# Attention with the values as the stationary side, and probabilities divided before they are turned

## The chip, the cores and the metric

The kernel runs on one core of a Trainium2 chip. The metric is device time in microseconds of one execution. A core has TensorE (PE in the profile, its weight loads PEld), VectorE (DVE), ScalarE (ACT), GpSimd (POOL) and SyncE (SP, which issues most DMAs). Each runs its own list of instructions in order; they meet at semaphores.

## The reference

One inference step of a two-layer decoder in float32: a prompt of 1024 tokens and a group of 8 x 4 sample tokens. Layer 0 mixes tokens by a gated linear recurrence, layer 1 by sliding-window attention. Each layer also attends to a memory of 256 rows with 4 heads, and is followed by a gated feed-forward part. What the change touches is this, for the memory and for the window (the sample tokens have code of their own):

```
s = jnp.einsum('blhd,bmhd->bhlm', q, mk) * MEM_HEAD_DIM ** -0.5
p = jax.nn.softmax(s, axis=-1)
mo = jnp.einsum('bhlm,bmhd->blhd', p, mv)

s = jnp.einsum('bnqkgd,bnskd->bnkgqs', qb, kk) * SW_HEAD_DIM ** -0.5
p = sink_softmax(jnp.where(mask, s, NEG), sinks)    # p / (sum + exp(sink - max))
o = jnp.einsum('bnkgqs,bnskd->bnqkgd', p, vv)
```

Heads are 64 wide. A prompt token of the window attention sees 256 positions: its own block of 128 and the one before.

## The kernel before

Attention of the prompt is done in five **pairs**. Pair 0 (layer 0) and pair 1 (layer 1) are memory attention of four heads; pairs 2 to 4 are the window attention of four heads each. A pair is a loop of 19 **steps** and 16 **rounds**; a round is one head (`h2` says which of two that share 128 partitions) times two tiles of 128 queries (`i`). Rounds are spread over steps as a pipeline, and every engine runs its own copy of the loop: in step s

- PE makes the scores of rounds s and s+1 (`both_scores`, L1855, even steps), turns the probabilities of round s-2 (`prompt_turn`, L1866, four 128x128 transposes into bank `B_PT`), multiplies turned probabilities of round s-3 by the values (`prompt_rows`, L1881) into rows of queries by 64 columns of bank `B_RO`, and in even steps turns the divided rows of two rounds (`prompt_out`, L1889) into features by queries in the other half of the same bank;
- DVE divides the rows of round s-3 (`prompt_rows`, `attn_rows`), takes sum and reciprocal of round s-2 (`prompt_rinv`, L1273), the maximum of round s (`prompt_max`; with the mask for the window, L1249), and in even steps the low part of the output (`prompt_lo`);
- ACT copies the turned probabilities out of PSUM (`prompt_turn`, L649), runs exp of round s-1 (`prompt_exp`, L741), and in even steps writes the high part of the output (`prompt_hi`).

Nearly all elementwise DVE operations go through helpers, and so have line L1151 (`tt`) or L1154 (`stt`); ACT's copies have L649. They are told apart by their tiles.

The 32 sample rows take part in the same steps (transposes of cached keys L1901, scores L1912, a turn in step 15, values L1946 in step 17). Between its own parts PE runs **filling work**, given by `fill(s, 0)` and `fill(s, 1)`. For a window pair these are, in steps 1 to 9, two output groups per step (`out_group`, L1699: six matmuls of 512 columns that add the attention output of the pair before, through the output weights, into banks 6 and 7), later the projections for the next pair (L1662). DVE adds each output group to `x` (`add_group`, called by `second(s, 0)` and `second(s, 1)`); the order of DVE's step is

```
first(s)
prompt_rows(ROUNDS * p + s - 3)
prompt_rinv(ROUNDS * p + s - 2, g is not None)
prompt_max(ROUNDS * p + s, ...)
second(s, 0)
prompt_lo(p, (s - 4) // 2)      # even steps
second(s, 1)
```

`first(s)` carries gains and reciprocals of queries and keys at a few steps. Weights are split into a high and a low part, `w_hi` by ACT (L621) and `w_lo` by GpSimd (L625), and PE waits for them before it uses them.

## Time and profile before

| what | us |
|---|---|
| median of 3 runs | 2969.16 |
| lowest and highest run | 2966.54, 2975.88 |
| profiled execution, its own time | 2965.9 |
| its span | 2964.1 |
| PE busy in the span | 2766.7 |
| DVE, ACT, POOL busy | 1600.8, 784.3, 854.9 |
| granted TensorE clock, mean over the span | 0.956 |

The profile is of one execution. Start times in it count from the span's start. A row's busy time is how long its instructions ran; the idle time behind it is what the engine stood still ahead of them, with the instruction that ended the wait. TensorE's granted clock is 1.00 at 2.4 GHz and about 0.5 at 1.2 GHz. Matmuls are pipelined: the start of the next group says more of their rate than their own duration.

### The profile page before, as it was taken

Reading aid. Unit: us, or ns where it says so; the run is one execution under the profiler, and the core shown is the slowest. Engines: PE = TensorE matmul, PEld = TensorE weight load, DVE = VectorE, ACT = ScalarE, POOL = GpSimd, SP = SyncE. Lnnn points to the kernel's source line nnn. Section 1 sums busy time; section 2 is a strip of 40 time slices with the busy share of each in tenths; the row PEclk is TensorE's granted clock in tenths of the full one; section 3 lists DMA queues with packets and bytes.
Section 4 is the critical chain, followed back from the end, with each engine's and each line's share of the span. In section 5 each row is a group of like instructions: output and inputs, shape, how many; then the busy total and the mean of one; then the engine's idle time right before and its main releaser. Section 6 shows DMA issues by size and latency. Waiting matters only on the chain.

```text
span 2964.1 us, 43118 instructions
## 1 busy us (share of the span) xinstructions
PE 2766.7 (93%) x16162; PEld 2507.6 (85%) x16162; DVE 1600.8 (54%) x2717; ACT 784.3 (26%) x1404; POOL 854.9 (29%) x522
## 2 busy tenths in 40 slices
PE   5899999999799999999998788998889999999998
PEld 5678888988599999999987677777779999999997
DVE  4234444344646666666665323444555666666665
ACT  4431222112422222122223422443432221222220
POOL 5003322233333433333424000001044333334330
PEclk8989999999799999999999979898889999999999
DMA  4121011110121211111122020101012111111211
...
DMA packets 186039, 135.51 MB, mean 46 GB/s; under 512 B 19617, under 2 KB 175457, under 8 KB 185889
## 3 DMA queue, kind: packets, MB, share of 16 engines
...
## 4 chain that ended last, share of the span: by engine, by line
PE 81%; PEld 6%; DVE 5%; ACT 3%; issue 3%; POOL 2%; PEldq 1%; DMA 0%; ACTq 0%; SPq 0%; DVEq 0%
PE ps L1662 45%; PE ps L1720 13%; PE ps L1699 7%; PEld ps L1662 3%; PE ps L1881 2%; PEld ps L2003 2%; PE ps L1688 1%; POOL w_lo L625 1%; PE ps L1855 1%; PE ps L1866 1%; PE ps L1946 1%; PE ps L1912 1%; DVE x L1154 1%; DVE normed_gained L1151 1%; ACT w_hi L621 1%
## 5 line engine op out<-in xcount | busy, mean ns | idle before, releaser
L1151 DVE TENSOR_TENSOR x<-x,ps 128x512 f32<-128x512 f32 (+1 forms) x1086 | 705.0, 683 | 451.9 <-PE ps L1720 371.1
L1662 PE MATMUL ps<-hT_hi,w_hi 128*128 128x352 f32 x2976 | 678.7, 331 | 20.4 <-POOL w_lo L625 18.6
L625 POOL TENSOR_TENSOR w_lo<-w_raw,w_hi 128x1024 fp32r<-128x1024 f32 x150 | 366.6, 2463 | 1082.8 <-ACT w_hi L621 910.4
L1662 PE MATMUL ps<-hT_lo,w_hi 128*128 128x352 f32 x2976 | 672.7, 328 | 0.0
L1662 PE MATMUL ps<-hT_hi,w_lo 128*128 128x352 f32 x2976 | 666.9, 326 | 0.0
L1662 PEld LDWEIGHTS ps<-hT_hi,w_lo 128*128 128x128 f32 x2976 | 532.8, 190 | 57.5 <-issue 0.7
L1662 PEld LDWEIGHTS ps<-hT_hi,w_hi 128*128 128x128 f32 x2976 | 513.9, 192 | 23.9 <-issue 13.1
L1662 PEld LDWEIGHTS ps<-hT_lo,w_hi 128*128 128x128 f32 x2976 | 516.9, 191 | 3.4 <-issue 1.9
L1720 PE MATMUL ps<-w_pair_hi,m_hi_lo 128*128 128x512 f32 x1120 | 350.0, 394 | 0.0
L1076 POOL TENSOR_TENSOR w_pair_lo<-w_pair_sum,w_pair_hi 128x512 fp32r<-128x512 f32 x100 | 128.6, 1295 | 435.3 <-ACT w_pair_hi L649 435.3
L1699 PE MATMUL ps<-w_hi,m_hi_lo 128*128 128x512 f32 (+1 forms) x688 | 232.2, 420 | 12.6 <-POOL w_lo L625 8.8
L1720 PE MATMUL ps<-w_pair_lo,m_hi_lo 128*128 128x512 f32 x560 | 219.8, 392 | 0.0
L649 ACT ACTIVATE m_hi_lo<-x_pair_sum 128x512 fp32r<-128x512 f32 x100 | 62.6, 633 | 554.3 <-PE ps L1720 322.0
L1720 PEld LDWEIGHTS ps<-w_pair_hi,m_hi_lo 128*128 128x128 f32 x1120 | 195.4, 188 | 0.0
L1699 PEld LDWEIGHTS ps<-w_hi,m_hi_lo 128*128 128x128 f32 (+1 forms) x688 | 119.9, 188 | 53.0 <-DVE x L1154 13.5
L1076 POOL TENSOR_TENSOR w_pair_lo<-w_pair_raw,w_pair_hi 128x512 fp32r<-128x512 f32 x40 | 51.2, 1300 | 311.7 <-ACT w_pair_hi L649 311.7
L1699 PE MATMUL ps<-w_lo,m_hi_lo 128*128 128x512 f32 (+1 forms) x344 | 139.8, 407 | 0.0
L1070 POOL TENSOR_TENSOR w_pair_sum<-w_pair_raw 128x512 f32<-128x512 f32 x100 | 127.0, 1299 | 0.0
L1720 PEld LDWEIGHTS ps<-w_pair_lo,m_hi_lo 128*128 128x128 f32 x560 | 105.1, 188 | 24.5
L621 ACT ACTIVATE w_hi<-w_raw 128x1024 fp32r<-128x1024 f32 x62 | 64.2, 1052 | 201.5 <-PEq L1679 174.5
L821 ACT ACTIVATE w_hi<-w_raw 128x1024 fp32r<-128x1024 f32 x88 | 88.1, 1048 | 110.5 <-DVE gated L1151 110.0
L1154 DVE SCALAR_TENSOR_TENSOR x<-ps,hg_row_rstd,x 128x512 f32<-128x512 f32 (+1 forms) x108 | 79.2, 747 | 63.9 <-issue 32.0
...
## 6 DMA issues: line engine op xcount, KB each, us to landing
...
```

Of the source, the lines that this page charges most:

```text
L621: nc.scalar.activation(slot(0, s), raw[:, raw_slot(j), :], ACT.Copy).then_inc(w_hi, 1)
L625: nc.gpsimd.tensor_tensor(slot(1, s), raw[:, z, :], slot(0, s).bitcast(F32), ALU.subtract).then_inc(w_lo, 1)
L649: nc.scalar.activation(out, in_, fn, **kw).then_inc(steps.sem, 1)
L821: nc.scalar.activation(slot(0, (ODD if odd else EVEN)[z]), raw[:, z, :], ACT.Copy).then_inc(w_hi, 1)
L1070: nc.gpsimd.tensor_tensor(ysum[:, Y_BUF[p], :], y_block(*a), y_block(*b), ALU.add if sign > 0 else ALU.subtract).then_inc(yP.sem, 1)
L1076: nc.gpsimd.tensor_tensor(ycomb[1][:, RING[p], :], y_source(p), ycomb[0][:, RING[p], :].bitcast(F32), ALU.subtract).then_inc(yP.sem, 1)
L1151: return V_.tensor_tensor(out, a, b, op)
L1154: return V_.scalar_tensor_tensor(out=out, in0=a, scalar=s, in1=b, op0=op0, op1=op1)
L1662: return mmul(ps[:, b0 + g, 0:TW], slot(a, s)[:, P * k:P * k + P], hT[b][:, k, TW * g:TW * g + TW], start=m < 3, stop=m >= 69)
L1699: ins = mmul(ps[0:rows(i), b0 + n, :], m_rows(b, p, i), slot(a, s)[:, 512 * n:512 * n + 512], start=q == 0, stop=q == len(steps) - 1)
L1720: ins = mmul(ps[:, b, :], xcomb[v][RING[p]][:, P * j:P * j + P], ycomb[a][:, RING[p], :], start=q == 0, stop=q == 2)
L1881: ins = mmul(ps[:, B_RO, P * h2 + 64 * i:P * h2 + 64 * i + 64], probT[:, 256 * c + P * i:256 * c + P * i + P], rhs, start=c == cs[0], stop ...
```

## The change

The rows of queries by columns, their division and their turn go away. The values become the stationary operand: for a pair of rounds (both `h2`) the new `prompt_feats` multiplies values (128 positions by 64 columns) with turned probabilities (128 positions by 128 queries), `h2` 0 into partitions 0 to 63 and `h2` 1 into partitions 64 to 127 of bank `B_RO`, and the result is already features by queries. It needs both rounds' turned probabilities, so there are two buffers `probT`; the second lies where the memory's key rows lay, and ACT waits once in pairs 0 and 1 until these are stored. The division moves ahead of the turn: `prompt_norm` multiplies the probabilities in SBUF by the reciprocal of their sum, and PE's turn waits for it (`vN`) in place of exp.

```diff
--- before.py
+++ after.py
@@ -255,9 +255,8 @@
 
         sq = at("head_squares", 9472, T)
         prob = at("prob", 13696, 2 * 512)[:, :].rearrange("p (a n) -> p a n", a=2)
-        probT = at("probT", 17792, 512)
+        probT = [at("probT0", 17792, 512), at("probT1", 21280, 512)]
         sq2 = at("head_squares2", 13696, T)
-        orow = at("attn_rows", 19840, 2 * P)[:, :].rearrange("p (i c) -> p i c", i=2)
         st = at("attn_round_stats", 20864, 4 * 10)
         HS = at("q_row_rstd", 21024, 8 * NPT)
         SR = at("q_sample_rstd", 23328, TS)
@@ -327,13 +326,13 @@
                       Steps(sem("head_norm_vec"), ["n"]))
 
 
-        aSC, aPT, aPV, aOT = (Steps(sem("scores_pe"), ["sc"]), Steps(sem("probT_pe"), ["pt"]),
-                              Steps(sem("attn_rows_pe"), ["pv"]), Steps(sem("attn_turn_pe"), ["ot"]))
+        aSC, aPT, aPV = (Steps(sem("scores_pe"), ["sc"]), Steps(sem("probT_pe"), ["pt"]),
+                         Steps(sem("attn_feats_pe"), ["pv"]))
         aE, aSK, aC = (Steps(sem("exp_act"), ["exp"]), Steps(sem("sink_act"), ["sink"]),
                        Steps(sem("probT_act"), ["pt"]))
-        vM, vS, vD, vR, vO = (Steps(sem("max_vec"), ["max", "neg"]), Steps(sem("scaled_max_vec"), ["max"]),
+        vM, vS, vD, vR, vN = (Steps(sem("max_vec"), ["max", "neg"]), Steps(sem("scaled_max_vec"), ["max"]),
                               Steps(sem("den_vec"), ["den"]), Steps(sem("rinv_vec"), ["rinv"]),
-                              Steps(sem("attn_rows_vec"), ["o"]))
+                              Steps(sem("prob_vec"), ["p"]))
 
 
         sT = Steps(sem("sample_pe"), ["kt0"] + [x for b in range(1, NB) for x in (f"sc{b - 1}", f"kt{b}")]
@@ -734,7 +733,7 @@
 
                     wait(act, aPT, r - 2, "pt")
                 if r >= 4:
-                    wait(act, vO, r - 4, "o")
+                    wait(act, vN, r - 4, "p")
                 for i in range(2):
                     buf = prob[:, r % 2, 256 * i:256 * i + 256]
                     src = ps[:, B_SC + r % 2, 256 * i:256 * i + 256] if sink is None else buf
@@ -747,17 +746,20 @@
 
             def prompt_turn(r):
                 wait(act, aPT, r, "pt")
-                if r >= 1:
-                    wait(act, aPV, r - 1, "pv")
-                A(probT[:, :], ps[:, B_PT, :], ACT.Copy, aC, r, "pt")
+                if r >= 2:
+                    wait(act, aPV, r // 2 - 1, "pv")
+                if r in (1, ROUNDS + 1):
+
+                    act.wait_ge(stored, 16 * (2 if r == 1 else NS0 + 2))
+                A(probT[r % 2][:, :], ps[:, B_PT, :], ACT.Copy, aC, r, "pt")
 
             def prompt_hi(p, k):
 
-                wait(act, aOT, 8 * p + k, "ot")
+                wait(act, aPV, 8 * p + k, "pv")
                 if p >= 2:
                     act.wait_ge(out_ready, OUTG * (OUT0[1] + p - 2) + 4 * (k % 4) + 4)
                 half, q = k // 4, k % 4
-                A(m_hi[:, half, 256 * q:256 * q + 256], ps[:, B_RO, 256:512], ACT.Copy, oA, p, f"{k}")
+                A(m_hi[:, half, 256 * q:256 * q + 256], ps[:, B_RO, 0:256], ACT.Copy, oA, p, f"{k}")
 
             def sample_turn(p, b, n):
                 wait(act, sT, p, f"kt{b}")
@@ -1272,21 +1274,17 @@
                     wait(dve, vD, r - 2 * ROUNDS, "den")
                 V_.reciprocal(st[:, c + 8:c + 10], den).then_inc(vR.sem, 1)
 
-            def prompt_rows(r):
-                c, h2 = 10 * (r % 4), r % 2
-                wait(dve, aPV, r, "pv")
-                if r >= 2:
-
-                    wait(dve, aOT, r // 2 - 1, "ot")
+            def prompt_norm(r):
+                c = 10 * (r % 4)
                 wait(dve, vR, r, "rinv")
-                tt(orow[:, :, 64 * h2:64 * h2 + 64], ps[:, B_RO, P * h2:P * h2 + P].rearrange("p (i d) -> p i d", i=2),
-                   st[:, c + 8:c + 10].unsqueeze(2).to_broadcast([P, 2, HD])).then_inc(vO.sem, 1)
+                pr = prob[:, r % 2, :].rearrange("p (i m) -> p i m", i=2)
+                tt(pr, pr, st[:, c + 8:c + 10].unsqueeze(2).to_broadcast([P, 2, 256])).then_inc(vN.sem, 1)
 
             def prompt_lo(p, k):
                 half, q = k // 4, k % 4
                 wait(dve, oA, p, f"{k}")
                 dst = slice(256 * q, 256 * q + 256)
-                tt(m_lo_p[:, half, dst], ps[:, B_RO, 256:512], m_hi[:, half, dst].bitcast(F32),
+                tt(m_lo_p[:, half, dst], ps[:, B_RO, 0:256], m_hi[:, half, dst].bitcast(F32),
                    ALU.subtract).then_inc(oV.sem, 1)
 
             def sample_blocks():
@@ -1343,10 +1341,9 @@
                         sample_lo(p)
                     if s == S_SSC + NB + 1:
                         sample_scale(p, g)
-                    if 3 <= s < ROUNDS + 3:
-                        prompt_rows(ROUNDS * p + s - 3)
                     if 2 <= s < ROUNDS + 2:
                         prompt_rinv(ROUNDS * p + s - 2, g is not None)
+                        prompt_norm(ROUNDS * p + s - 2)
                     if s < ROUNDS:
                         half, _, h2 = at_round(s)
                         prompt_max(ROUNDS * p + s, None if g is None else 3 * (2 * half + h2) + g)
@@ -1858,7 +1855,7 @@
                             ins.then_inc(aSC.sem, 1)
 
             def prompt_turn(r):
-                wait(pe, aE, r, "exp")
+                wait(pe, vN, r, "p")
                 if r >= 1:
                     wait(pe, aC, r - 1, "pt")
                 for i in range(2):
@@ -1867,27 +1864,24 @@
                                                   prob[:, r % 2, 256 * i + P * c:256 * i + P * c + P], ident)
                 ins.then_inc(aPT.sem, 1)
 
-            def prompt_rows(r, window):
-                half, q, h2 = at_round(r)
-                wait(pe, aC, r, "pt")
-                if r >= 1:
-                    wait(pe, vO, r - 1, "o")
+            def prompt_feats(p, k, window):
+
+                half, q, _ = at_round(2 * k)
+                wait(pe, aC, ROUNDS * p + 2 * k + 1, "pt")
+                if k:
+                    wait(pe, oV, p, f"{k - 1}")
+                elif p > 2:
+                    wait(pe, oV, p - 1, "7")
                 for i in range(2):
-                    t = 2 * q + i
-                    cs = [c for c in range(2) if not window or t + c > 0]
+                    tile = 2 * q + i
+                    cs = [c for c in range(2) if not window or tile + c > 0]
                     for c in cs:
-                        hc = slice(P * half + 64 * h2, P * half + 64 * h2 + 64)
-                        rhs = vwin[:, t - 1 + c, hc] if window else vmem[:, c, hc]
-                        ins = mmul(ps[:, B_RO, P * h2 + 64 * i:P * h2 + 64 * i + 64],
-                                   probT[:, 256 * c + P * i:256 * c + P * i + P], rhs,
-                                   start=c == cs[0], stop=c == 1)
+                        for h2 in range(2):
+                            hc = slice(P * half + 64 * h2, P * half + 64 * h2 + 64)
+                            v = vwin[:, tile - 1 + c, hc] if window else vmem[:, c, hc]
+                            ins = mmul(ps[64 * h2:64 * h2 + 64, B_RO, P * i:P * i + P], v,
+                                       probT[h2][:, 256 * c + P * i:256 * c + P * i + P], start=c == cs[0], stop=c == 1)
                 ins.then_inc(aPV.sem, 1)
-
-            def prompt_out(r):
-                wait(pe, vO, r, "o")
-                for i in range(2):
-                    ins = nc.tensor.transpose(ps[:, B_RO, 256 + P * i:256 + P * i + P], orow[:, i, :], ident)
-                ins.then_inc(aOT.sem, 1)
 
             def sample_keys(p, b, n):
 
@@ -1952,12 +1946,8 @@
 
                 for s in range(STEPS):
                     r = ROUNDS * p + s
-                    if 3 <= s < ROUNDS + 3:
-                        if s == 3 and p > 2:
-                            wait(pe, oV, p - 1, "7")
-                        if s >= 5:
-                            wait(pe, oV, p, f"{(s - 5) // 2}")
-                        prompt_rows(r - 3, window)
+                    if s >= 4 and s % 2 == 0:
+                        prompt_feats(p, (s - 4) // 2, window)
                     if 2 <= s < ROUNDS + 2:
                         if S_KT + 1 <= s < S_KT + NB + 1:
                             wait(pe, sA, p, f"kt{s - S_KT - 1}")
@@ -1977,8 +1967,6 @@
                         sample_turn(p, window)
                     if s == S_SPV:
                         sample_rows_mm(p, window)
-                    if s >= 4 and s % 2 == 0:
-                        prompt_out(r - 3)
                     fill(s, 1)
 
             def hgrn_head(h, j):
```

DVE's list, in a window pair: from the last addition of one step to the masked maximum of the next (`x` is the residual, `prob` the probabilities, `attn_round_stats` the sums and reciprocals). Before:

```order
L1151 TENSOR_TENSOR x<-x,ps 128x512 [waits x_added,out_ready]
L1151 TENSOR_TENSOR attn_rows<-ps,attn_round_stats 128x2x64 [waits rinv_vec,attn_turn_pe,attn_rows_pe]
L1151 TENSOR_TENSOR attn_round_stats<-attn_round_stats 128x2 [waits sink_act,exp_act]
L1273 RECIPROCAL attn_round_stats<-attn_round_stats 128x2 [waits den_vec]
L1249 ISA prob,attn_round_stats<-ps,consts 128x256 [waits probT_pe,scores_pe]
```

And in the changed kernel:

```order
L1153 TENSOR_TENSOR x<-x,ps 128x512 [waits x_added,out_ready]
L1153 TENSOR_TENSOR attn_round_stats<-attn_round_stats 128x2 [waits sink_act,exp_act]
L1275 RECIPROCAL attn_round_stats<-attn_round_stats 128x2 [waits den_vec]
L1153 TENSOR_TENSOR prob<-prob,attn_round_stats 128x512 [waits rinv_vec]
L1251 ISA prob,attn_round_stats<-ps,consts 128x256 [waits probT_pe,scores_pe]
```

The 128x2x64 scaling of the rows is gone, and a 128x512 multiplication of the probabilities stands behind the reciprocal.

PE's list at the start of an odd step and then of an even step of the same pair (`probT` turned probabilities, `v_window` the values, `k_window` the keys, `m_hi_lo` the attention output of the pair before). Before:

```order
L1699 MATMUL ps<-w_lo,m_hi_lo 128x512
L1881 MATMUL ps<-v_window,probT 128x64 [waits attn_rows_vec,probT_act,pair_out_vec]
L1881 MATMUL ps<-v_window,probT 128x64 x3
L1866 MATMUL ps<-consts,prob 128x128 [waits probT_act,exp_act,sample_act]
L1866 MATMUL ps<-consts,prob 128x128 x3
L1699 MATMUL ps<-w_hi,m_hi_lo 128x512 [waits x_added]
```

In the changed kernel, odd step:

```order
L1696 MATMUL ps<-w_lo,m_hi_lo 128x512
L1863 MATMUL ps<-consts,prob 128x128 [waits probT_act,prob_vec,sample_act]
L1863 MATMUL ps<-consts,prob 128x128 x3
L1696 MATMUL ps<-w_hi,m_hi_lo 128x512 [waits x_added]
L1696 MATMUL ps<-w_hi,m_hi_lo 128x512
```

In the changed kernel, even step:

```order
L1882 MATMUL ps<-probT_68,v_window 64x128 [waits pair_out_vec,probT_act]
L1882 MATMUL ps<-probT_69,v_window 64x128
L1882 MATMUL ps<-probT_68,v_window 64x128
L1882 MATMUL ps<-probT_69,v_window 64x128
L1863 MATMUL ps<-consts,prob 128x128 [waits probT_act,prob_vec,sample_act]
L1863 MATMUL ps<-consts,prob 128x128 x3
L1852 MATMUL ps<-k_window,q_heads 128x256 [waits max_vec]
```

The values' matmuls left the odd step and come in the even one, eight together; the turn waits for `prob_vec`, the new multiplication, where it waited for `exp_act`.

## Rows read from the trace of the kernel before

**Rows 1.** The page, part 4: the chain that ended last, by engine.
```profile
PE 81%; PEld 6%; DVE 5%; ACT 3%; issue 3%; POOL 2%; PEldq 1%; DMA 0%; ACTq 0%; SPq 0%; DVEq 0%
```
**Rows 2.** Table by stretches (start:end, length, busy times, clock, DMA), second window pair.
```profile
1930.00:2040.00 110.00, 99.72 (x609) 84.33 (x610) 54.61 (x187) 49.53 (x130) 9.41 (x4) 0.89 0.12 35
```
**Rows 3.** Waits ahead of the values' matmuls, L1881: idle us, times.
```profile
  DVE m_hi_lo L1151: 34.5, 36
```
**Rows 4.** In order of time (start, duration, engine, operation), pair 3, steps 1 and 2.
```profile
1949.94 0.60 PE L1866 MATMUL ps<-consts,prob 128*128 128x128 f32 x4
1950.14 0.69 DVE L1151 TENSOR_TENSOR x<-x,ps 128x512 f32<-128x512 f32 x1 [1.76 <-PE ps L1699]
1950.74 0.15 DVE L1151 TENSOR_TENSOR attn_round_stats<-attn_round_stats 128x2 f32<-128x2 f32 x1
1950.93 0.17 DVE L1273 RECIPROCAL attn_round_stats<-attn_round_stats 128x2 f32<-128x2 f32 x1
```
**Rows 5.** Groups of DVE by form, 90 to 2160 us: busy, mean ns, idle before.
```profile
L1151 DVE TENSOR_TENSOR x_pair_sum<-gated 128x512 f32<-128x512 f32 x50 | 33.5, 687 | 2.4
L1151 DVE TENSOR_TENSOR m_hi_lo<-gated,m_hi_lo 128x512 fp32r<-128x512 f32 x20 | 30.2, 1512 | 7.8 <-ACT m_hi_lo L649 7.8
L1151 DVE TENSOR_TENSOR m_hi_lo<-ps,m_hi_lo 128x256 fp32r<-128x256 f32 x40 | 17.0, 424 | 53.0 <-ACT m_hi_lo L649 52.8
```
**Rows 6.** In order of time, PE, pair 3, start of step 5.
```profile
1965.89 1.00 PE L1881 MATMUL ps<-v_window,probT 128*128 128x64 f32 x8
1966.73 0.61 PE L1866 MATMUL ps<-consts,prob 128*128 128x128 f32 x4
1967.09 0.71 PE L1699 MATMUL ps<-w_hi,m_hi_lo 128*128 128x512 f32 x2
```
**Rows 7.** In order of time, pair 3, step 3.
```profile
1957.06 0.61 PE L1866 MATMUL ps<-consts,prob 128*128 128x128 f32 x4
...
1957.55 0.19 DVE L1151 TENSOR_TENSOR q_heads<-q_heads,q_sample_rstd 128x32 f32<-128x32 f32 x1
```
**Rows 8.** In order of time, PE, pair 3, step 14.
```profile
2025.75 0.44 PE L1889 MATMUL ps<-consts,attn_rows 128*128 128x128 f32 x2 [2.49 <-DVE attn_rows L1151]
```
**Rows 9.** In order of time, pair 0, steps 4 and 5.
```profile
112.87 1.13 PE L1855 MATMUL ps<-k_mem,q_heads 64*128 64x256 f32 x8 [1.23 <-ACT prob L741]
...
115.53 0.42 DVE L1151 TENSOR_TENSOR m_hi_lo<-ps,m_hi_lo 128x256 fp32r<-128x256 f32 x1 [0.64 <-ACT m_hi_lo L649]
116.01 1.10 PE L1881 MATMUL ps<-v_mem,probT 128*128 128x64 f32 x8 [0.40 <-DVE m_hi_lo L1151]
```
**Rows 10.** In order of time, pair 1, steps 8 and 12.
```profile
1674.60 0.61 PE L1866 MATMUL ps<-consts,prob 128*128 128x128 f32 x4
1674.61 1.32 DVE L1220 TENSOR_SCALAR k_window<-ps,params 128x1056 f32<-128x1056 f32 x1 [3.45 <-ACT head_squares L649]
...
1695.34 6.75 DVE L1224 RECIPROCAL head_squares<-head_squares 128x1056 f32<-128x1056 f32 x1
...
1698.62 0.66 PE L1866 MATMUL ps<-consts,prob 128*128 128x128 f32 x4 [1.51 <-ACT k_cacheT L649]
...
1702.12 1.26 DVE L1151 TENSOR_TENSOR k_window<-k_window,head_squares 128x1056 f32<-128x1056 f32 x1
```
**Rows 11.** In order of time, PE, pair 3, step 6.
```profile
1971.71 0.61 PE L1866 MATMUL ps<-consts,prob 128*128 128x128 f32 x4
1972.25 1.13 PE L1855 MATMUL ps<-k_window,q_heads 64*128 64x256 f32 x8
1973.31 0.74 PE L1699 MATMUL ps<-w_hi,m_hi_lo 128*128 128x512 f32 x2
```
**Rows 12.** In order of time, pair 4, step 11.
```profile
2116.20 4.68 POOL L625 TENSOR_TENSOR w_lo<-w_raw,w_hi 128x1024 fp32r<-128x1024 f32 x2 [54.74 <-ACT w_hi L621]
...
2116.82 1.76 DVE L1151 TENSOR_TENSOR attn_round_stats<-attn_round_stats 128x2 f32<-128x2 f32 x1
```
**Rows 13.** Table by stretches, pair 0 and end of pair 4.
```profile
148.00:152.00 4.00, 2.13 (x20) 1.92 (x20) 0.36 (x2) 2.54 (x8) 0.00 (x0) 1.00 0.00 0
2123.00:2130.00 7.00, 4.71 (x34) 3.59 (x34) 4.89 (x26) 4.87 (x16) 0.00 (x0) 1.00 0.20 61
2130.00:2155.00 25.00, 20.37 (x88) 18.26 (x89) 4.99 (x23) 6.52 (x18) 0.00 (x0) 0.51 0.00 1
```

## The prediction

> **What bounds the kernel now.** I read the page first: TensorE is busy 93% of the span, and the chain of work that ended last is PE for 81% of it [rows 1]. So a microsecond put on or taken off TensorE's path counts in full unless it falls into a wait. The change touches only the five attention pairs: two against the memory (pair 0 near 95 to 200 us, pair 1 near 1636 to 1740 us) and three window pairs (1821 to 2154 us). The table by stretches has PE busy 99.7 of 110 us in the second window pair [rows 2]: its idle time is where waits can be won, its busy time where matmuls can be won. The list of one line's waits then says what the old arrangement cost: before the probability-times-value matmuls (L1881) PE sat idle 34.5 us in all, 36 times, for the low-part eviction m_hi_lo [rows 3]. That wait exists because the turned output is made in the middle of an even step and its bank is needed at the start of the next. In the new code the bank is written every second step only, so this wait goes. I then read single steps in order of time, because the change adds a wait at the start of each step.
>
> **The new wait in window pairs, steps 2 to 10.** In the order, DVE's program of a step is: sums and reciprocal of the round two back, the new `prob` multiplication, then the masked maximum, then two additions into x. The second addition of the step before waits for PE's last output group of that step. So the new multiplication stands behind an addition that starts only when PE has finished everything of the step before, and the turn of the next step now waits for it. The kernel before lets the turn run as soon as exp is done.
>
> The length of this chain comes out of two views. PE's turn at 1949.94 starts as the group ends; the addition starts at 1950.14 (0.20 later), the next DVE instruction at 1950.74 (0.60), the reciprocal at 1950.93 (0.19) [rows 4]. The multiplication can start 0.20 behind that. Its own price is not in the trace: it is 128x512, both operands in SBUF. The nearest row is `x_pair_sum<-gated` 128x512, 687 ns; an upper one is `m_hi_lo<-gated`, also 128x512, at 1512 ns, a lower one `m_hi_lo<-ps`, half the size, at 424 ns; I take 0.69, the row of the same size, operands and output type [rows 5]. The ends would change each of the 27 steps by +0.82 or -0.27 us; the upper one is a mean over operations beside GpSimd, which works only 9.4 of the 110 us of rows 2, so I give it a third of its weight: -7 to +7 us. To reach PE takes 0.06 us: an eviction that starts at 115.53 and takes 0.42 lets PE go at 116.01 [rows 9]. So the turn starts 0.20+0.60+0.19+0.20+0.69+0.06 = 1.94 us after the group ends.
>
> Against it stands what left the place. At step 5 of the second window pair the values' matmuls start at 1965.89 and the turn at 1966.73: 0.84 us [rows 6]. On odd steps they are gone; on even steps the new matmuls of two rounds lie inside the 1.94 us. So steps 3 to 10 cost 1.94 - 0.84 = 1.10 us each and step 2, which had no such matmuls, 1.94 us. Per window pair 1.94 + 8 x 1.10 = 10.7 us, for three 32.2 us. Step 3 of the second and third pair is worse: there the query scaling ends at 1957.74 [rows 7], behind it come sums, reciprocal and multiplication (0.38 + 0.69), so the turn moves from 1957.06 to about 1959.1, 2.0 instead of 1.1: +1.9 us for the two. The removed turns of the output give back about 0.25 us each at steps 4, 6 and 8: -2.3 us. Sum here: +31.8 us.
>
> **Window pairs, steps 11 to 18.** Behind step 10 the first two pairs wait for w_lo anyway, so the removed m_hi_lo wait of step 11 gives nothing. At step 14 DVE has the gain of the next queries and a sample operation first; PE's output turn already waits 2.49 us there, until 2025.75 [rows 8]. Now the turn of round 12 and the scores wait for the same and the multiplication: +2.1 us, twice. What is saved is the matmuls and output turns outside the waits, about 2.1 us per pair. So 0 for these two. The last pair has no filling work: the chain copy, exp, sink, sums, multiplication is about 0.9 us longer per step, but each even step lost 1 to 2 us to the bank before; I take +1. Window pairs together: +33 us.
>
> **Memory pairs.** Here no addition stands ahead. Turn, copy, two exps and the next scores follow on one another, and PE idles 1.23 us for the exp ahead of the scores at 112.87 [rows 9]. At the start of the next step it idles 0.40 us more for the bank. At the first steps the multiplication enters this ring twice: +1.8 us. From step 4 on PE reaches the turn 0.8 us earlier on odd steps (no values' matmuls, no wait for the bank) and the ring pulls in by up to 0.8 us per two steps. I count -3 us for pair 0 with its end, where output turn and DVE scaling go. Pair 1 has two long DVE operations ahead of the multiplication: the key gain at step 8, which ends 1.3 us after the turn of that step was made (+2) and, at step 12, a reciprocal of 6.75 us and a product that ends near 1703.4; PE made its turn at 1698.62 and did not care [rows 10]. Now it cannot before 1704.4: +5.7 us, of which most stays, since the next round was only held by 1 us before. Pair 1: +5 us. Memory pairs: +2 us.
>
> **The matmuls themselves.** Two rounds are eight matmuls of two passes each before and after; before the passes move 64 columns past 128, now 128 past 64. One round took 0.84 us, two 1.68 us [rows 6]. If two column halves run beside each other as the two row halves of the scores do (8 passes of 256 columns in 1.06 us, 1972.25 to 1973.31; one after another, at the turns' 0.36 us for four of 128 columns, they would need 1.4 us) [rows 11], two rounds take about 0.9 to 1.3 us; if not, 16 passes at 0.09 to 0.11, 1.4 to 1.8 us. I take 1.2 us plus edges of 0.18. That is a gain of 0.1 to 0.2 us where PE is the bound, which is rounding. The other end costs 0.6 us at some 13 of the 40 places: +8 us; the good end gains 5.
> On the edges: from the turn to the scores 0.54 us pass (1971.71 to 1972.25) where turn to output group takes 0.36 (1966.73 to 1967.09) [rows 6, 11]. The Trainium skill, "TensorEngine Tiling (Array Packing)", section Key Properties, says that changing the tiling mode drains TensorE; the 0.18 us agrees. By that rule 40 groups have two such edges, 14 us, of which those in steps 4 to 10 vanish in the new wait; the sum would be some 4 us more.
>
> **GpSimd beside it.** A two-element DVE operation issued at 2116.82 took 1.76 us while GpSimd's w_lo split ran from 2116.20 [rows 12]. The new multiplication reads SBUF twice in the same way. Splits run mostly in steps 11 to 15, some eight in the window pairs; at the worst each holds one multiplication for 1.5 us: 0 to +12 us; I take 0, as there PE mostly waits for that very split.
> The Trainium skill, "SBUF — State Buffer", section SBUF: two separate sides, calls this an exclusive lock for a whole instruction; the row agrees. By that rule a multiplication that starts first would also hold the split back by 0.7 us, and w_lo is waited for there: 4 us more.
>
> **Other edits.** The new wait of ACT for stored rows (probT1 lies on k_mem_rows) costs nothing: SP issues that store ahead of the last loads before the pair, and the copy of round 1 comes in step 3. DVE's small `attn_rows` operations go where DVE is not the bound.
>
> **Sum.** +33 +2 = +35 us on the profiled execution's 2965.9 us (span 2964.1): 3001 us. The median of the runs is 2969.2, 3 us higher, and the runs reach from 2966.5 to 2975.9, so up to 3004 us is the same forecast. Its own range is 2990 to 3014.
>
> **Rivals.**
> 1. The clock falls. TensorE had 0.51 of its clock (the 1.2 GHz level) in 2130 to 2155 us, behind a stretch at 1.00 (2.4 GHz) in which it was busy 4.71 of 7 us [rows 13]. With 1.94 us idle in each step of 5 to 6 us the window pairs come near that share; against it, 148 to 152 us was busy 2.13 of 4 us and kept 1.00 [rows 13]. A step holds about 4 us of PE work; at the lower clock it takes some 3 us more. If 7 of the 27 steps fall: +20 us, 3021 us. Chance 0.22.
> 2. The column halves run one after another: +8 us, and more in pair 0: 3010 us. Chance 0.12.
> 3. The other side: the chain is shorter than I think, as DVE's queue has already run past the additions, or additions start earlier. Then the gains stand alone: 34.5 us of bank waits, of which perhaps half was path, 9 us of output turns and up to 13 us of paired matmuls: -30 us, 2936 us. It decides at one point: whether the turn in steps 3 to 10 starts more than 0.84 us behind the last output group. For it speaks only the large idle sum of rows 3; against it the order and the release of the addition by PE in rows 4. Chance 0.07.
> 4. The stall is there, but the memory pairs and the late steps win 25 us by the freed bank: 2976 us or less, about no change. Chance 0.11.
>
> **How the numbers follow.** The forecast has 0.48. The range reaches from rival 4 to behind rival 1 and takes in the GpSimd bound: 2976 to 3028 us. A change under 0.3%, 9 us, cannot be told from none here. Slower by more than that: forecast, rivals 1 and 2 and a third of rival 4, 0.86; the same 0.07; faster 0.07.
>
> **What would show it.** PE's idle time ahead of the turn should be led by the DVE multiplication of `prob`, some 40 us in all; the turn in step 5 should start 1.9 us behind the last output group; the multiplication should take 0.69 us; the wait for m_hi_lo ahead of the values' matmuls should be gone; 16 passes of them should take 0.9 to 1.3 us; the granted clock in the window pairs should stay near 0.88. A turn that starts at once would make the forecast wrong, and a clock of 0.7 there would make it too low.

## The result and the profile after

The changed kernel is slower, and by more than twice what was forecast: 3045.9 us (3045.0 to 3049.7, 4 runs) against 2967.9 us (2964.9 to 2975.9, 4 runs) of the kernel before in the same session, a ratio of 1.0256 (95% interval 1.0233 to 1.0279). The forecast was 3001 us with a range to 3028. The profiled execution took 3049.7 us, span 3047.9, which is 83.8 more than the 2964.1 of before.

Where TensorE waits now is in the list of groups of PE alone (line, operation, operands, count, busy us and mean ns, idle us ahead of it and who ended most of it):

```profile
L1863 PE MATMUL ps<-consts,prob 128*128 128x128 f32 x320 | 57.5, 308 | 99.4 <-issue 57.7 <-DVE prob L1153 41.7
L1882 PE MATMUL ps<-probT,v_window 128*64 128x128 f32 x360 | 29.8, 315 | 2.0 <-issue 1.3 <-ACT probT L648 0.7
L1882 PE MATMUL ps<-probT,v_mem 128*64 128x128 f32 x256 | 19.4, 298 | 0.8 <-issue 0.8
```

The turn (L1863) has 99.4 us of idle time ahead of it. In the same list of the kernel before it had 2.7:

```profile
L1881 PE MATMUL ps<-v_window,probT 128*128 128x64 f32 x360 | 54.0, 299 | 9.7 <-DVE m_hi_lo L1151 7.6 <-issue 1.3 <-ACT probT L649 0.7
L1866 PE MATMUL ps<-consts,prob 128*128 128x128 f32 x320 | 52.1, 288 | 2.7 <-ACT k_cacheT L649 2.1 <-issue 0.6
L1881 PE MATMUL ps<-v_mem,probT 128*128 128x64 f32 x256 | 35.5, 284 | 7.7 <-DVE m_hi_lo L1151 6.9 <-issue 0.8
L1889 PE MATMUL ps<-consts,attn_rows 128*128 128x128 f32 x80 | 17.7, 307 | 7.6 <-DVE attn_rows L1151 7.2
```

So +96.7 us came ahead of the turn; ahead of the values' matmuls 17.4 - 2.8 = 14.6 us went, and with the output turns another 7.6: 74.5 us net. Much of the new wait is put down to "issue". That is the same wait: a row in order of time below ends in `<-issue` while the multiplication that it waited for ended just before.

The table by stretches from the first to the last turn of each pair, PE alone (start:end, length, busy, granted clock, DMA share, GB/s), before:

```profile
102.00:185.00 83.00, 67.43 (x448) 0.96 0.08 26
1643.00:1723.00 80.00, 66.84 (x445) 0.98 0.09 27
1831.00:1923.00 92.00, 85.16 (x535) 0.91 0.09 18
1950.00:2041.00 91.00, 84.15 (x550) 0.94 0.12 39
2066.00:2141.00 75.00, 66.75 (x440) 0.93 0.05 15
```

and after:

```profile
105.00:193.00 88.00, 64.59 (x420) 0.92 0.08 24
1659.00:1750.00 91.00, 64.21 (x420) 0.92 0.07 24
1860.00:1964.00 104.00, 82.34 (x512) 0.87 0.08 16
1992.00:2101.00 109.00, 86.46 (x530) 0.87 0.11 37
2132.00:2225.00 93.00, 66.63 (x415) 0.84 0.04 12
```

Every pair is longer (5, 11, 12, 18 and 18 us), while TensorE's busy time fell in four of them and rose in pair 3 (86.46 us against 84.15), and the granted clock is lower in each. That suggests splitting a span into three parts, which is what the rest of this document works with. From the table in stretches of 4 us: idle is length minus busy; **lost by clock** is busy time times (1 - granted clock), since at the 1.2 GHz level half of the busy time is the price of the level; **work** is what remains. Summed over the whole span, and beside it idle and lost for the five stretches of the pairs alone, in us, one trace each (e-numbers are the experiments). Where the stretches are cut moves a work or a lost entry by up to some 1.5 us:

| kernel | span | idle | work | lost by clock | idle in pairs | lost in pairs |
|---|---|---|---|---|---|---|
| before | 2964.1 | 197.4 | 2666.4 | 100.3 | 50.8 | 19.0 |
| before, again (b2) | 2971.9 | 197.6 | 2669.7 | 104.5 | 50.5 | 23.6 |
| after | 3047.9 | 273.1 | 2639.5 | 135.2 | 120.3 | 42.4 |
| after, again (a2) | 3039.9 | 270.7 | 2643.6 | 125.6 | 119.5 | 39.8 |
| e1 multiplication early | 2971.1 | 219.6 | 2633.8 | 117.7 | 71.5 | 27.6 |
| e2 no division | 2931.0 | 191.6 | 2636.4 | 102.9 | 47.6 | 14.4 |
| e3 old matmuls | 3160.5 | 318.9 | 2679.7 | 161.9 | 163.5 | 68.3 |
| e4 fill | 3032.1 | 233.3 | 2680.7 | 118.0 | 86.1 | 31.4 |
| e6 halves apart | 3040.2 | 274.0 | 2644.5 | 121.7 | 120.0 | 37.0 |
| e7 old matmuls, mult. ahead | 3045.3 | 245.5 | 2670.8 | 129.0 | 93.5 | 40.5 |
| e8 sample ops behind | 2958.9 | 214.6 | 2635.9 | 108.3 | 67.3 | 27.7 |
| e9 halves | 2969.8 | 217.9 | 2634.6 | 117.3 | 70.1 | 23.3 |
| e10 before, sample behind | 2965.7 | 199.5 | 2668.7 | 97.4 | 51.4 | 16.7 |
| e11 before, shifted | 2984.2 | 196.7 | 2671.9 | 115.6 | 50.8 | 21.8 |

The change by these parts: idle +75.7, work -26.9, lost by clock +34.9, together +83.7. Between the second traces of the two kernels (a2 less b2) they are +73.1, -26.1 and +21.1, together +68.1: the idle part repeats, the clock part varies with the execution.

**A window step.** In order of time, pair 3, start of step 5, the place of [rows 6]:

```profile
2014.17 0.40 PE L1696 MATMUL ps<-w_lo,m_hi_lo 128*128 128x512 f32 x1
2014.60 0.69 DVE L1153 TENSOR_TENSOR x<-x,ps 128x512 f32<-128x512 f32 x1 [0.28 <-PE ps L1696]
2015.21 0.15 DVE L1153 TENSOR_TENSOR attn_round_stats<-attn_round_stats 128x2 f32<-128x2 f32 x1
2015.40 0.17 DVE L1275 RECIPROCAL attn_round_stats<-attn_round_stats 128x2 f32<-128x2 f32 x1
2015.60 0.69 DVE L1153 TENSOR_TENSOR prob<-prob,attn_round_stats 128x512 f32<-128x512 f32 x1
2016.39 0.63 PE L1863 MATMUL ps<-consts,prob 128*128 128x128 f32 x4 [1.82 <-issue]
```

The forecast chain, link by link: the last output group ends, the addition starts, 0.61 later the sums, 0.19 the reciprocal, 0.20 the multiplication, 0.79 the turn. From the addition to the turn 1.79 us (forecast 1.74), and TensorE idles 1.82.

**A step whose chain is longer, and the clock behind it.** Pair 3, steps 2 and 3 [rows 7 is step 3 of before]:

```profile
1992.26 0.66 PE L1863 MATMUL ps<-consts,prob 128*128 128x128 f32 x4 [1.78 <-DVE prob L1153]
1992.85 1.99 PE L1852 MATMUL ps<-k_window,q_heads 64*128 64x256 f32 x8
...
2002.86 0.81 PE L1863 MATMUL ps<-consts,prob 128*128 128x128 f32 x4 [2.39 <-DVE prob L1153]
```

and the table by stretches around step 3:

```profile
1999.00:2003.00 4.00, 1.61 (x14) 1.00 0.02 4
2003.00:2007.00 4.00, 4.00 (x13) 0.57 0.00 0
```

TensorE was busy 1.61 of 4 us (16 matmuls of two columns and two of 32, then the wait of 2.39 us), and in the next 4 us it had 0.57 of its clock: the 1.2 GHz level for most of them. The eight scores of step 2 took 1.99 us, where [rows 11] shows 1.13. Not every pause does this. In steps 5 to 9 of the same pair waits of 1.82 and 0.80 us take turns, and the clock stays at its upper level:

```profile
2016.00:2050.00 34.00, 27.84 (x190) 1.00 0.00 1
```

**A memory step.** Pair 0, step 5, the place of [rows 9]:

```profile
118.50 0.60 ACT L648 ACTIVATE k_cacheT<-ps 128x512 f32<-128x512 f32 x1 [1.90 <-PE ps L1895]
119.00 0.38 ACT L648 ACTIVATE m_hi_lo<-ps 128x256 fp32r<-128x256 f32 x1
119.41 0.42 DVE L1153 TENSOR_TENSOR m_hi_lo<-ps,m_hi_lo 128x256 fp32r<-128x256 f32 x1 [0.64 <-ACT m_hi_lo L648]
119.75 0.15 DVE L1275 RECIPROCAL attn_round_stats<-attn_round_stats 128x2 f32<-128x2 f32 x1
119.94 0.69 DVE L1153 TENSOR_TENSOR prob<-prob,attn_round_stats 128x512 f32<-128x512 f32 x1
120.73 0.63 PE L1863 MATMUL ps<-consts,prob 128*128 128x128 f32 x4 [1.46 <-issue]
```

There is no addition into x here, yet the multiplication stands behind work that waits all the same: the low-part eviction, which waits for ScalarE's copy of the high part, which stands behind ScalarE's copy of the turned cache keys. The same holds at steps 5, 7, 9 and 11 of both pairs: 1.46, 1.46, 2.27 and 2.26 us, 14.9 us together. At step 12 of pair 1:

```profile
1716.01 6.75 DVE L1226 RECIPROCAL head_squares<-head_squares 128x1056 f32<-128x1056 f32 x1 [0.44 <-ACT head_squares L648]
...
1722.79 1.26 DVE L1153 TENSOR_TENSOR k_window<-k_window,head_squares 128x1056 f32<-128x1056 f32 x1
1723.97 0.16 DVE L1275 RECIPROCAL attn_round_stats<-attn_round_stats 128x2 f32<-128x2 f32 x1
1724.16 0.69 DVE L1153 TENSOR_TENSOR prob<-prob,attn_round_stats 128x512 f32<-128x512 f32 x1
1724.95 1.08 PE L1863 MATMUL ps<-consts,prob 128*128 128x128 f32 x4 [6.76 <-issue]
```

### The profile page after: what moved, and what is told of

Same layout as the page of the kernel before. It is cut to its first block, busy times and chain, and to the rows that moved or that the text cites. A ratio compares the mean times of both kernels' runs of the same rounds, so it can differ in the third digit from the quotient of the medians.

```text
span 3047.9 us, 42834 instructions
## 1 busy us (share of the span) xinstructions
PE 2774.8 (91%) x16082; PEld 2488.2 (82%) x16082; DVE 1635.7 (54%) x2717; ACT 783.5 (26%) x1404; POOL 855.5 (28%) x522
## 4 chain that ended last, share of the span: by engine, by line
PE 79%; PEld 6%; DVE 5%; issue 4%; ACT 3%; POOL 2%; PEldq 1%; DMA 0%; ACTq 0%; SPq 0%; DVEq 0%
PE ps L1659 44%; PE ps L1717 13%; PE ps L1696 7%; PEld ps L1659 3%; PEld ps L1991 2%; PE ps L1863 2%; PE ps L1852 2%; PE ps L1685 1%; PE ps L1940 1%; POOL w_lo L624 1%; PE ps L1882 1%; PE ps L1906 1%; DVE x L1156 1%; DVE normed_gained L1153 1%; ACT prob L740 1%
## 5 line engine op out<-in xcount | busy, mean ns | idle before, releaser
L1863 PE MATMUL ps<-consts,prob 128*128 128x128 f32 x320 | 57.5, 308 | 99.4 <-issue 57.7
L1863 PEld LDWEIGHTS ps<-consts,prob 128*128 128x128 f32 x320 | 38.1, 154 | 119.4 <-issue 69.3
L823 ACT ACTIVATE w_hi<-w_raw 128x1024 fp32r<-128x1024 f32 x88 | 88.1, 1048 | 110.5 <-DVE gated L1153 110.0
```

Of the source, the lines that this page charges most:

```text
L823: nc.scalar.activation(slot(0, (ODD if odd else EVEN)[z]), raw[:, z, :], ACT.Copy).then_inc(w_hi, 1)
L1863: ins = nc.tensor.transpose(ps[:, B_PT, 256 * c + P * i:256 * c + P * i + P], prob[:, r % 2, 256 * i + P * c:256 * i + P * c + P], ident)
```

## The experiments

**Theory A.** The cost is the place of the multiplication in VectorE's queue, behind operations that wait for the other engines' last work of a step; the pauses that this makes in TensorE also pull its clock down. **Rivals.** B: the clock's fall has nothing to do with the pauses. C: the multiplication's own 0.69 us is paid wherever it stands. D: the new form of the matmuls costs time or clock.

### e1: the multiplication one step earlier in VectorE's program

```diff
-                    if 2 <= s < ROUNDS + 2:
-                        prompt_rinv(ROUNDS * p + s - 2, g is not None)
-                        prompt_norm(ROUNDS * p + s - 2)
 ...
                     if second:
                         second(s, 0)
+                    if 1 <= s < ROUNDS + 1:
+                        prompt_rinv(ROUNDS * p + s - 1, g is not None)
+                        prompt_norm(ROUNDS * p + s - 1)
```

> Changed kernel, but the sums, the reciprocal and the multiplication of prob stand one step earlier in VectorE's program: behind the first addition into x of the step in which exp of that round is made, ahead of the low-part eviction and of the second addition. Theory A (the place in VectorE's queue is the cost: the multiplication stood behind an addition, or behind a low-part eviction, that waits for TensorE's or ScalarE's last work of the step): TensorE's idle time ahead of the turn falls from 99 us to under 20, the clock that was lost to those pauses comes back (lost work by clock from 139 to about 105 us), time 2930 us (2915 to 2950). Rival B (the clock's fall has nothing to do with the pauses): the idle goes, the clock stays, 2965 us. Rival C (the multiplication's own 0.69 us is what the path pays, wherever it stands): above 3000 us.

Measured: 2966.5 us (2963.0 to 2978.8, 12 runs), ratio to the kernel before 0.9983 (0.9964 to 1.0001). With nearly the same work as after, 53.5 us of idle time and 17.5 us lost by clock went (the 139 us of the expectation are 135.2 in the table). The same place in pair 3, in order of time:

```profile
1969.02 0.15 DVE L1153 TENSOR_TENSOR attn_round_stats<-attn_round_stats 128x2 f32<-128x2 f32 x1
1969.21 0.17 DVE L1275 RECIPROCAL attn_round_stats<-attn_round_stats 128x2 f32<-128x2 f32 x1
1969.41 0.69 DVE L1153 TENSOR_TENSOR prob<-prob,attn_round_stats 128x512 f32<-128x512 f32 x1
1969.60 0.40 PE L1696 MATMUL ps<-w_lo,m_hi_lo 128*128 128x512 f32 x1
...
1970.20 0.63 PE L1863 MATMUL ps<-consts,prob 128*128 128x128 f32 x4 [0.21 <-issue]
1970.36 0.68 DVE L1153 TENSOR_TENSOR x<-x,ps 128x512 f32<-128x512 f32 x1
```

The multiplication now runs beside the last output group, and the turn waits 0.21 us where it waited 1.82. Theory A and not C: only the place of the multiplication changed, together with the sums and the reciprocal ahead of it, and 79 us went. The number was missed on the slow side (2930 expected, 2915 to 2950): 41.4 us stay ahead of the turn where I expected under 20, most of them in the memory pairs (16.3) and in the late steps. Why they stay there is argued, not shown: the multiplication lengthens the ring of exp, multiplication, turn, copy, exp. The measured time is also the one that rival B named (2965 us), and about half of the added loss by clock came back. So e1 settles C, and it takes e4 to settle B.

### e2: no division

```diff
-                    wait(act, vN, r - 4, "p")
+                    wait(act, vR, r - 4, "rinv")
 ...
-                        prompt_norm(ROUNDS * p + s - 2)
 ...
-                wait(pe, vN, r, "p")
+                wait(pe, aE, r, "exp")
+                if r % ROUNDS == ROUNDS - 1:
+                    wait(pe, vR, r, "rinv")
```

> Changed kernel without the multiplication of prob (the output is left undivided in the five attention pairs); the turn waits for exp alone as in the kernel before (in the last round of a pair also for the reciprocal). It prices the rest of the change: column halves, no output turns, bank written every second step. Theory A: the idle ahead of the turn falls to under 5 us and the clock to the level of before: 3046 - 95 - 35 = 2916 us (2905 to 2930), some 50 us under the kernel before. Rival D (the new form of the matmuls costs clock or time by itself): 2960 us or more.

Measured: 2929.7 us (2918.7 to 2932.9, 4 runs), ratio 0.9848 (0.9815 to 0.9881). 11.7 us of idle time stay ahead of the turn (expected under 5), and the median lies at the upper edge of the expected 2905 to 2930. Rival D falls: the other parts of the change, column halves, no output turns and the bank that is written every second step, don't cost anything. Without any division they are some 40 us faster than the kernel before; that includes what the kernel before pays for scaling its rows, as this kernel divides nowhere. What the early division costs in the changed kernel is then 3045 - 2930 = 115 us.

### e3 and e7: the kernel before with only the early division

e3 puts the multiplication at the place that it has in the changed kernel, and the attention rows are copied where they were scaled:

```diff
                     if 3 <= s < ROUNDS + 3:
                         prompt_rows(ROUNDS * p + s - 3)
                     if 2 <= s < ROUNDS + 2:
                         prompt_rinv(ROUNDS * p + s - 2, g is not None)
+                        prompt_norm(ROUNDS * p + s - 2)
```

> Kernel before with only the early division: prob is multiplied by 1/sum ahead of the turn at the same place as in the changed kernel, the turn waits for it, the attention rows are then copied instead of scaled; values' matmuls and output turns as before. Theory A: in steps 3 to 10 the values' matmuls stand ahead of the waiting turn and lie inside the wait, so those steps cost the same as in the changed kernel; outside them the old matmuls and turns come back: 3055 us (3040 to 3070), the clock loss near that of the changed kernel. Rival D (the new matmuls are to blame for more than a third of the loss): 3020 us or less.

Measured: 3160.3 us (3157.6 to 3163.0, 4 runs), ratio 1.0634 (1.0601 to 1.0666): 105 us over my number. The start of step 5 of pair 3 shows why:

```profile
2089.75 1.00 PE L1888 MATMUL ps<-v_window,probT 128*128 128x64 f32 x8
2089.95 0.69 DVE L1152 TENSOR_TENSOR x<-x,ps 128x512 f32<-128x512 f32 x1 [0.48 <-PE ps L1706]
2090.79 0.29 DVE L1282 COPY attn_rows<-ps 128x128 f32<-128x128 f32 x1 [0.15 <-PE ps L1888]
...
2091.38 0.69 DVE L1152 TENSOR_TENSOR prob<-prob,attn_round_stats 128x512 f32<-128x512 f32 x1
2092.17 0.63 PE L1873 MATMUL ps<-consts,prob 128*128 128x128 f32 x4 [1.42 <-issue]
```

I had put the values' matmuls inside the wait. But the copy of the rows waits for these matmuls, and the multiplication stands behind the copy, so the chain only begins when they are done. e7 moves the copy behind:

```diff
-                    if 3 <= s < ROUNDS + 3:
-                        prompt_rows(ROUNDS * p + s - 3)
                     if 2 <= s < ROUNDS + 2:
                         prompt_rinv(ROUNDS * p + s - 2, g is not None)
                         prompt_norm(ROUNDS * p + s - 2)
+                    if 3 <= s < ROUNDS + 3:
+                        prompt_rows(ROUNDS * p + s - 3)
```

> As e3_old_values (kernel before with only the early division), but in VectorE's program the sums, the reciprocal and the multiplication of prob stand ahead of the copy of the attention rows, which waits for the values' matmuls of the same step. In e3 the turn waited 1.42 us in each window step although the values' matmuls (0.84 us) ran first: the multiplication stood behind that copy. Theory A': with the copy behind it, the values' matmuls lie inside the chain again, the wait at the turn falls to about 1.0 us in window steps and each step is about 1.2 us shorter than in e3: 80 steps, less clock: 3160 - 80 - 20 = 3060 us (3035 to 3085). Rival (the old matmuls and output turns are what made e3 slow): above 3120 us.

Measured: 3050.0 us (3047.4 to 3057.5, 4 runs), ratio 1.0252 (1.0211 to 1.0294), and the turn waits 0.98 us in the window steps. One copy of 0.29 us behind instead of ahead is worth 110 us, where I had expected 100 in all. It also says what the column halves are worth beside the late multiplication: e7 does 27 to 31 us more work than after and takes 4 to 7 us more, since its matmuls lie inside a wait that is there anyway (245.5 us of idle time against 270.7 and 273.1).

### e4: something for TensorE to do inside the wait

```diff
             def prompt_turn(r):
-                wait(pe, vN, r, "p")
                 if r >= 1:
                     wait(pe, aC, r - 1, "pt")
+                k = r % ROUNDS
+                if r >= 2 * ROUNDS and k <= 12:
+                    for m in range(4 if k in (4, 6, 8, 10) else 12):
+                        nc.tensor.transpose(ps[:, B_PT, P * (m % 4):P * (m % 4) + P], ident, ident)
+                wait(pe, vN, r, "p")
```

> Changed kernel with 12 more turns of the identity (4 in rounds 4, 6, 8 and 10) ahead of each wait for the multiplied prob in rounds 0 to 12 of the three window pairs, into the bank that the turn overwrites: no use, they keep TensorE busy inside the wait (about 0.09 us each at full clock, 1.1 us for 12, where the waits are 0.8 to 2.4 us). Theory A with the clock as part of it (the granted clock falls because TensorE pauses): the work lost by clock in the window pairs, 55 us in the changed kernel, falls by 15 to 30 us and the time to about 3025 us (3010 to 3038), although work was added. Rival B (the clock does not follow the pauses): the time stays at 3046 us or rises to 3060.

Measured: 3027.5 us (3025.7 to 3034.0, 4 runs), ratio to before 1.0187 (1.0157 to 1.0218), that is 16 to 18 us faster than the changed kernel (3043.5 and 3045.9) with 37 to 41 us more work. The pairs by stretches, where the three window pairs had 0.87, 0.87 and 0.84:

```profile
1857.00:1961.00 104.00, 93.07 (x625) 0.92 0.07 16
1989.00:2095.00 106.00, 94.62 (x641) 0.92 0.12 38
2122.00:2210.00 88.00, 73.64 (x530) 0.96 0.04 13
```

Work lost by clock, from the first turn of pair 2 to the last of pair 4: after 43.4 and 40.4 us, fill 25.3, before 24.8 and 29.5. (The 55 us named in the expectation was a coarser sum over longer stretches.) The chain of waits is the same in both kernels; only what TensorE does meanwhile differs. So rival B falls: the pauses pull the clock down, and that share of the loss, some 16 us in the window pairs, comes back when they are filled. None of it lies in steps 5 to 9, where nothing had been lost; it is in steps 2 and 3 and from step 11 on.

### e8, e9, e10: further places in the queues

e8 is e1 with three moves:

```diff
@@ VectorE, pair
-                    if s == S_SSC + NB + 1:
-                        sample_scale(p, g)
 ...
+                    if s == S_SPT:
+                        sample_turn(p, g)
                     if 1 <= s < ROUNDS + 1:
                         prompt_rinv(ROUNDS * p + s - 1, g is not None)
                         prompt_norm(ROUNDS * p + s - 1)
-                    if s == S_SPT:
-                        sample_turn(p, g)
+                    if s == S_SSC + NB + 1:
+                        sample_scale(p, g)
@@ ScalarE, prompt_exp: the sink's exp ahead of the two exps of the round
```

> e1 with three more moves: ScalarE makes the sink's exp ahead of the two exps of the round, VectorE scales the sample probabilities of step 14 behind the multiplication, and copies the turned sample probabilities of step 15 ahead of it. Theory: in e1 TensorE still waits 2.2 us at step 15 and 1.7 us at step 16 of the window pairs and 3.2 at step 17 of the last: the first two go, the tail of each round is 0.28 us shorter. 2966 - 10 - 5 = 2951 us (2940 to 2960). Rival (those waits are ScalarE's table loads and GpSimd's split beside VectorE): 2963 us or more.

Measured: 2963.3 us (2958.8 to 2973.8, 12 runs), ratio to before 0.9960 (0.9941 to 0.9979): the lowest median with the division, 0.4% below the kernel before. That it is faster than e1 isn't shown, as their intervals overlap. It stays above my 2940 to 2960, at the number of the rival: of the waits named, step 15 fell from 2.21 to 0.68 us in pairs 2 and 3 (in the last pair it stayed at 2.38), step 16 from 1.70 to 1.29, and step 17 of the last pair from 3.22 to 3.15. Whether the causes that the rival names hold the rest was not tested.

e9 divides in halves, so that the first half is multiplied while ScalarE makes the second exp:

```diff
+                for i in range(2):
+                    wait(dve, aE, r, ("e0", "exp")[i])
 ...
+                    V_.reciprocal(st[:, c + 8 + i:c + 9 + i], den).then_inc(vR.sem, 1)
+                    wait(dve, vR, r, ("r0", "rinv")[i])
+                    V_.tensor_scalar(pr, pr, st[:, c + 8 + i:c + 9 + i], None, ALU.mult).then_inc(vN.sem, 1)
```

> e8 with the division in two halves: each of the two exps of a round signals by itself, and VectorE makes sum, reciprocal and a 128x256 multiplication by one column for each half, so that the first half is multiplied while ScalarE makes the second exp. Theory: the tail behind the second exp shrinks by about 0.3 us, which pays where the ring exp, multiplication, turn, copy, exp bounds (the memory pairs and the last window pair, some 45 steps, about half of them on the path): 2951 - 8 = 2943 us (2932 to 2955). Rival (the additional small operations of VectorE eat it up): 2951 us or more.

Measured: 2968.5 us (2962.4 to 2978.3, 12 runs), ratio 0.9976 (0.9956 to 0.9996). The rival's number holds (2951 us or more): idle time is 217.9 us against 214.6, nothing won. That the small operations ate the gain isn't shown by itself. That it is slower than e8 isn't shown, as their intervals overlap.

e10 takes one move of e8 into the kernel before:

```diff
-                    if s == S_SSC + NB + 1:
-                        sample_scale(p, g)
 ...
+                    if s == S_SSC + NB + 1:
+                        sample_scale(p, g)
                     if s == S_SPT:
                         sample_turn(p, g)
```

> Kernel before with one of the moves of e8 alone: the scaling of the sample probabilities at step 14 stands behind the masked maximum of that step. In the kernel before TensorE's output turn waits 2.49 us there for attention rows that stand behind that scaling. Theory: the three waits of step 14 shrink by 2 us each, 2967 us, so that e8 at 2963 owes most of its lead to nothing but this; rival (what stands next in the queue takes the place): 2971 to 2973 us, and e8's lead is its own.

Measured: 2971.7 us (2964.9 to 2981.0, 12 runs), ratio 0.9999 (0.9985 to 1.0013). The wait for the attention rows fell from 7.2 to 2.2 us in all, and the whole idle time didn't (199.5 against 197.4): TensorE's wait for the low-part eviction ahead of the values' matmuls rose in its place, from 14.5 to 20.1 us. In the kernel before, this move is worth nothing; that e8 owes nothing to it either is inferred from that.

### e6: the two column halves one after the other

```diff
-                    for c in cs:
-                        for h2 in range(2):
+                    for h2 in range(2):
+                        for c in cs:
```

> Changed kernel, but the values' matmuls of one tile run first both row blocks of one head into columns 0 to 63, then both of the other into columns 64 to 127, instead of in turns. If the two column halves run beside each other only when their matmuls alternate, 16 passes take 1.4 us or more instead of 1.0 and the kernel gets 5 to 15 us slower, where the matmuls aren't inside a wait: 3055 us. If the order doesn't matter, 3046 us.

Measured: 3044.0 us (3039.2 to 3053.1, 5 runs), beside 3043.5 of the changed kernel in the same session. 16 passes of a pair of rounds, in this kernel and then in the changed one:

```profile
1881.03 1.15 PE L1882 MATMUL ps<-probT,v_window 128*64 128x128 f32 x16
```

```profile
1882.26 1.09 PE L1882 MATMUL ps<-probT,v_window 128*64 128x128 f32 x16
```

1.15 against 1.09 us: the order matters little, and no difference of the kernel's time is seen.

### b2, a2, e11: the clock in code that nobody changed

Between the last turn of pair 0 and the first of pair 1 the code is the same in all kernels, and yet the first trace of before lost 31.5 us by clock there and that of after 40.5.

> The kernel before once more, for a second trace of it: in the first one 31.5 us of TensorE's work were lost to a lower clock between the first and the second attention pair (185 to 1643 us), in five traces of kernels with the same code there 36.8 to 45.9 us. If that is chance of the execution, this trace shows up to 45 us there; if the changed kernels lose the clock there because of the pair ahead, it shows about 31 us again.

> The changed kernel once more, for a second trace and beside the others on one chip: 3046 us (3040 to 3052). If its waits set the clock, the work lost by clock in the stretches from the first to the last turn of the five pairs (42 us in the first trace, 19 us in the two traces of the kernel before) repeats within 5 us; if that was chance, it does not. Between the first and the second pair, 36 to 46 us, by chance.

Measured: before again 2973.7 us (one run), 35.5 us lost there; after again 3043.5 us (3041.0 to 3047.1, 4 runs; ratio 1.0244, 1.0219 to 1.0268), 40.9 us lost there. In the pairs the loss repeats: 42.4 and 39.8 against 19.0 and 23.6 (the expectation has 19 for both traces of the kernel before). The granted clocks of all executions say the same of the whole: 1 less the clock, times the span, is 167 us on average for the 4 of the changed kernel and 135 us for the 17 of the kernel before in that session. Between the pairs it looked less like chance than expected: three traces of the kernel before and its variant e10 have 31.5 to 35.5 us, ten of the changed kernel and the variants with the early division or without any 36.1 to 45.9. The difference lies in short spells of about 1.7 us lost each, from 50 to 550 us behind the last turn of pair 0, in the middle of dense work: two or three in the kernel before, four to seven in the others. So I moved the kernel before in time without giving it a pause:

```diff
+                if r == ROUNDS - 1:
+                    for m in range(60):
+                        nc.tensor.transpose(ps[:, B_PT, P * (m % 4):P * (m % 4) + P], ident, ident)
```

> Kernel before with 60 turns of the identity, of no use, ahead of the last turn of pair 0 (some 5.4 us of work at full clock): everything behind is moved by about 5 us, without a pause of TensorE. In the stretch from 50 to 550 us behind that turn, whose code is the same in all kernels, three traces of the kernel before (one with an edit behind that stretch) lost 3.4 to 5.1 us of work in short spells of low clock, ten of the changed kernel and its variants 5 to 13 us. Theory P (where the spells fall depends on when the work arrives, not on the pauses of the pair ahead): 7 us or more there, total 2971 + 5 + 4 = 2980 us. Theory Q (the pauses of the pair ahead carry over): 3.4 to 5.1 us there, total 2976 us.

Measured: 2979.8 us (2973.5 to 2988.6, 10 runs), ratio 1.0024 (1.0005 to 1.0043). In the stretch from 50 to 550 us its trace lost 8.5 us, five spells, and 41.8 us between the pairs, as the changed kernels do, with a shift of 6.1 us. But that trace is of an execution of 2986.0 us at a granted clock of 0.950, the second longest of the ten. Over all ten the clock is 0.953 (0.950 to 0.959), as in the 13 executions of the kernel before beside them (0.953, 0.950 to 0.958), and the median is 6.7 us longer, which the shift accounts for by itself. So a shift doesn't make the kernel lose more on average, and one trace can't tell theory P from Q or from chance of the execution. The same doubt holds for the three traces against ten: the 17 executions of the kernel before in the session of e10 reach from 0.949 to 0.960. The Trainium skill, "TensorE: Matmul & The Clock Gate", section What's actually happening, says that how many matmuls of the same kernel run slow varies with the phase of the clock gate's watch at its start; the granted clock of the kernel before, which varies from one execution to the next, agrees. What sets the places of the spells is not settled by these runs.

## Why the prediction was wrong in size

Time shift (after minus before) at marks of the two traces gives what each part of the sum was worth, and the span's +83.8 in full:

| part | forecast | measured |
|---|---|---|
| window pairs, steps 2 to 10 | +31.8 | +38.4 |
| window pairs, step 11 to the next pair | +1 | +18.3 |
| pair 0 | -3 | +6.3 |
| pair 1 | +5 | +11.3 |
| unchanged code before and between the pairs | 0 | +9.6 |

Between the second traces of the two kernels the shift is 68.0 us: window pairs +50.0, pair 0 +2.8, pair 1 +11.3, unchanged code +4.0. So a few us of each part are one execution's.

**The direction and the chain: right.** The multiplication took 691 ns (forecast 0.69, its other bound 1.51 not needed), the chain 1.79 us from the addition on, and pair 2 grew by 0.67 to 1.40 us a step (forecast 1.10), 8.6 us over steps 3 to 10 (forecast 8.8). Rival 3, the gains alone, is out: its deciding point, a turn more than 0.84 us behind the last group, came out against it. Sixteen passes took 1.09 us, inside 0.9 to 1.3, so rival 2 is out as well, and so is rival 4: the memory pairs and the late steps lost 36 us where it has them win 25. GpSimd added nothing to the multiplication (80 of them between 691 and 695 ns). But only five ran beside a w_lo split, and all five had started 0.26 to 0.46 us ahead of it, so the case of [rows 12], where the split is first, never came; those splits took 2.44 to 2.64 us, where the one at 96.1 us took 2.34.

**Failed step 1, the memory pairs (forecast +2, measured +17.6, in the second traces +14.1).** The sentence was "Here no addition stands ahead." It asked only for the one operation that I knew to wait, not for what stands ahead in the queue. The low-part eviction does, and it hangs on ScalarE's copy of the high part and of the cache keys: 14.9 us of waits at steps 5, 7, 9 and 11 of the two pairs. The -3 for the freed bank was read from [rows 9] as if the ring would close up; the ring got the multiplication instead. The 5.7 us of pair 1's step 12 were right (+5.5).

**Failed step 2, "0 for these two" and "+1" in steps 11 to 18 (measured +18.3).** The turn of step 14 waited 4.76 us in pairs 2 and 3, where before the output turn had waited 2.49 [rows 8]: the 2.1 us each were forecast (2.27 measured), but the matmuls and turns set against them didn't give it back, it seems because they lay inside waits. Step 11 waits 2.24 us and step 16 1.35, which the sum did not have. In the last pair, steps 12 to 17 wait 11.5 us (1.97, 1.79, 1.32, 2.70, 0 and 3.75) where I took +0.9 a step and set the old bank waits against it, which were 5.6 us in that pair.

**Failed step 3, the clock as a rival instead of a term.** Rival 1 had the mechanism and, by luck, about the amount: +20 us by 7 fallen steps of some 3 us. The changed kernel lost 35 us more than before in the first pair of traces and 21 in the second, 16 to 23 of it in the pairs. e4 shows that it follows the pauses. But of the 27 steps counted only four lost anything in the first trace (five in the second), 1.7 us each; the rest was lost in the late steps and the memory pairs, which the rival didn't count. At step 3 of pairs 3 and 4 the clock made 3.5 us of the forecast 2.0, at step 4 2.9 of 1.1, which is the 6.6 us missing in the first row of the table. "The window pairs come near that share" stood in the rival's own text; [rows 13] had shown 0.51 behind 4.71 of 7 us busy, beside a stretch busy 2.13 of 4 us that kept 1.00. That was reason enough for a term in the sum. The sign named in the prediction, a clock near 0.88, failed: from 1821 to 2154 us the kernel before had 0.88, and the changed one over the same code, 1850 to 2238 us, 0.83. The part in unchanged code, 4 to 10 us, I had no row for, and whether the change causes it is open.

**A row read wrongly.** The 34.5 us of [rows 3] were counted once for the matmuls and once for the weight loads of the same pauses. The list of PE alone has 14.5 us. It was the size of what the change could win by the freed bank, and it fed rivals 3 and 4 and the hope for the memory pairs. [rows 2] too is not quite what it is called: 1930 to 2040 us begins 20 us ahead of the first turn of the second window pair (1949.94), in the work between the pairs.
